# The same instructions in another order on every engine, in the prefix and own stages

**Profiler page.** How to read it: one execution, slowest core, us unless ns; L and a number is a source line. 1 busy time by engine, 2 the same in 40 slices (tenths; PEclk the granted TensorE clock), 3 DMA queues, 4 the chain that set the end, 5 groups by cost and what they waited for, 6 DMA issues and landing times.

```text
span 450.4 us, 8217 instructions; the slowest of 8 cores (439.9 to 450.4 us)
## 1 busy us (share of the span) xinstructions
PE 431.5 (96%) x3148; PEld 396.7 (88%) x3148; DVE 345.3 (77%) x636; ACT 279.7 (62%) x505; POOL 47.2 (10%) x82
## 2 busy tenths in 40 slices
PE   4989999999999999999999999999999999999994
PEld 1789999899999879888589999999999999999993
DVE  4988877877969896976376779887878778778783
ACT  4778656668756966757545667555555556556543
POOL 0013132222211231200002100000000000000001
PEclk9999999999999996999689999999999999999998
DMA  8994234636322221212924655555555555555102
GB/s 195 313 317 156 90 141 141 188 99 229 141 95 89 100 95 46 96 52 91 335 90 131 225 153 187 189 187 183 178 179 184 183 183 183 183 185 187 48 0 93
DMA packets 19972, 69.15 MB, mean 154 GB/s; under 512 B 2219, under 2 KB 2526, under 8 KB 19934
## 3 DMA queue, kind: packets, MB, share of 16 engines
q1 hardware_dynamic: 16190, 55.26, 38.1%
q0 software_dynamic: 3600, 13.11, 8.2%
q10 hardware_dynamic: 144, 0.26, 0.2%
HBM read 67.57 MB, written 1.05 MB: 152 GB/s over the span
## 4 chain that ended last, share of the span: by engine, by line
PE 80%; DMA 8%; ACT 4%; DVE 3%; SPq 2%; issue 2%; POOL 0%; DVEq 0%; ACTq 0%
PE kx_ps L592 9%; PE kx_ps L594 9%; PE kx_ps L593 8%; PE own_ps L592 8%; PE own_ps L594 7%; PE own_ps L593 7%; DMA x_cols_raw<-in_x_cols 4%; PE r_ps L592 4%; PE r_ps L594 4%; PE r_ps L593 4%; PE a_ps L592 4%; PE a_ps L594 4%; PE a_ps L593 4%; DMA x_rows_raw<-in_x_rows 2%; PE own_ps L747 2%
## 5 line engine op out<-in xcount | busy, mean ns | idle before, releaser
L1292 DVE TENSOR_TENSOR w_split<-w_raw,w_split 128x1024 fp32r<-128x1024 f32 x92 | 111.8, 1217 | 13.8 <-ACT w_split L983 13.5
L983 ACT ACTIVATE w_split<-w_raw 128x1024 fp32r<-128x1024 f32 x92 | 95.9, 1046 | 2.6 <-DMA w_raw<-in_stream 2.5
L592 PE MATMUL own_ps<-h_hi,w_split 128*128 128x258 f32 (+1 forms) x320 | 91.8, 287 | 1.1 <-issue 1.1
L594 PE MATMUL own_ps<-h_hi,w_split 128*128 128x258 f32 (+1 forms) x320 | 91.2, 285 | 0.0
L593 PE MATMUL own_ps<-h_lo,w_split 128*128 128x258 f32 (+1 forms) x320 | 91.2, 285 | 0.0
L592 PEld LDWEIGHTS own_ps<-h_hi,w_split 128*128 128x128 f32 x320 | 60.4, 189 | 2.4 <-issue 1.7
L593 PEld LDWEIGHTS own_ps<-h_lo,w_split 128*128 128x128 f32 x320 | 60.4, 189 | 0.5
L594 PEld LDWEIGHTS own_ps<-h_hi,w_split 128*128 128x128 f32 x320 | 60.2, 188 | 0.0
L1237 ACT ACTIVATE conv_gate<-gate_scaled,params 128x256 f32<-128x256 f32 x22 | 13.2, 602 | 36.1 <-DVE gate_scaled L1698 36.1
L593 PE MATMUL kx_ps<-w_split,gated_hi 128*128 128x512 f32 x88 | 34.8, 395 | 0.0
L594 PE MATMUL kx_ps<-w_split,gated_lo 128*128 128x512 f32 x88 | 34.8, 395 | 0.0
(11 more groups left out here) (391 smaller groups left out, 1136.8 us busy)
## 6 DMA issues: line engine op xcount, KB each, us to landing
w_raw<-in_stream SPq DMA_DIRECT2D x92, 512.0 KB, 3.6
x_cols_raw<-in_x_cols POOLq DMA_DIRECT2D x12, 512.0 KB, 5.5
x_rows_raw<-in_x_rows POOLq DMA_DIRECT2D x12, 512.0 KB, 4.8
x_own<-in_x_own SPq DMA_DIRECT2D x4, 384.0 KB, 7.0
wkl_raw<-in_wkl SPq DMA_DIRECT2D x4, 272.0 KB, 15.8
x_rows_raw<-in_x_rows SPq DMA_DIRECT2D x2, 512.0 KB, 17.9
x_cols_raw<-in_x_cols SPq DMA_DIRECT2D x2, 256.0 KB, 12.8
x_cols_raw<-in_x_cols SPq DMA_DIRECT2D x1, 512.0 KB, 18.8
```

The costliest lines, as they stand in the source:

```text
L592: pe.matmul(dst, lhs[0], rhs[0], start=first, stop=False, skip_group_check=check)
L594: return pe.matmul(dst, lhs[1], rhs[0], start=False, stop=last, skip_group_check=check)
L983: act.activation(w_parts[slot(n)][0], w_raws[slot(n)][:], ACT.Copy).then_inc(sem("w_hi"), 1)
L1292: dve.tensor_tensor(lo, w_raws[slot(n)][:], hi.bitcast(F32), ALU.subtract).then_inc(sem("w_lo"), 1)
```

**Old kernel.**

- time, median of 3 runs: 452.45 us (451.8 to 485.78)
- span of the profiled execution, slowest core: 450.4 us
- spans of its eight cores: 439.9 to 450.4 us
- TensorE products busy: 431.5 us (96%), 3148 instructions
- TensorE weight loads busy: 396.7 us (88%)
- VectorE busy: 345.3 us (77%)
- ScalarE busy: 279.7 us (62%)
- GpSimd busy: 47.2 us (10%)
- chain that ended last: TensorE 80%, DMA 8%, ScalarE 4%, VectorE 3%

**Task.**

```python
def reference(x, positions, norm1_w, w_in, gla_gk_w2, gla_gk_b, gla_norm_w, swa_sinks,
              w_out, norm2_w, w_up, conv_w, conv_b, w_down, final_norm_w):
    for l in range(DEPTH):                      # DEPTH = 1
        h = rms_norm(x, norm1_w[l])
        z = h @ w_in[l]
        g_q, g_k, g_v, g_r, g_low, s_q, s_k, s_v = jnp.split(z, offsets, axis=-1)
        o_gla = gla_mixer(g_q, g_k, g_v, g_r, g_low, ...)   # gated linear attention, 4 heads, a recurrent state
        o_swa = swa_sink_mixer(s_q, s_k, s_v, positions, ...)  # window of 128, rotary positions, sinks
        x = x + jnp.concatenate([o_gla, o_swa], axis=-1) @ w_out[l]
        x = x + conv_ffn(rms_norm(x, norm2_w[l]), w_up[l], conv_w[l], conv_b[l], w_down[l])
    return rms_norm(x, final_norm_w)
```

**Change tried.** The names in the four lists of `ORDER` are the same; their order differs. Names move by one to a few places in nearly every line. Among them: in the queue of loads, `wkl0` and `cols0a` come earlier and `w_0` later; `window` comes much earlier; on TensorE `KXc`, `KXb` and `KXa` of some tiles change places, `k0` goes ahead of `KXc_0` and `low` behind `KXd_0`, `vA` ahead of `pv1`, and `turn`, `span` and `rope` steps move by one place; after `KXa_13` only `KXb_13` and `KXc_13` change places, so that the list from `pv2` on is as it was. No instruction is added or removed. The diff, cut to the loads, to TensorE and to the end of ScalarE's list:

```diff
     "sp": """
-        params pos consts own0 own1 own2 own3 w_0 wkl0 w2 w_1 cols0b cols0a w_2 wlow w_3 wkl1 rows0 wkl2 cols1
-        wkl3 rows1 masks w_4 w_5 w_6 window w_7
+        pos params consts own0 own1 wkl0 own2 own3 w2 w_0 cols0a w_1 window cols0b w_2 rows0 wkl1 wlow
+        w_3 wkl2 cols1 wkl3 w_4 masks rows1 w_5 w_6 w_7
...
     "pe": """
-        posb rstd sk sv sq0 sq1 Ka_0 Kb_0 rope_sq0 Ka_1 rope_sq1 rcol lowT_0 Kb_1 pre_0 sq2 sq3 rope_sk lowT_1
-        cum_0 low pre_1 KXc_0 KXb_0 KXa_0 KXd_0 k0 rope_sq3 cum_1 Ka_2 score1_0 Kb_2 KXa_1 KXc_1 KXb_1 svT0
...
-        pre_8 Ka_9 span0 cum_8 Kb_9 vB turn0 KXc_8 KXa_8 lowT_9 KXb_8 KXd_8 pre_9 turn10 Ka_10 Kb_10 cum_9 pv1
-        vA KXc_9 KXa_9 lowT_10 KXb_9 KXd_9 pre_10 score2_0 Ka_11 score2_1 Kb_11 pv0 cum_10 lowT_11 pre_11 span1
-        KXc_10 KXa_10 KXb_10 KXd_10 span2 cum_11 Ka_12 Kb_12 span3 KXc_11 KXb_11 KXa_11 KXd_11 lowT_12 turn20
-        pre_12 span4 Ka_13 span5 cum_12 Kb_13 turn21 lowT_13 KXb_12 pre_13 KXc_12 span6 KXa_12 span7 cum_13
-        KXd_12 span8 KXa_13 KXc_13 KXb_13 KXd_13 pv2 vC S0 S1 intra0 gla0 intra1 gla1 osum0 osum1 win0 win1
-        spread0 win2 spread1 win3 part0 part1
+        posb rstd sk sv sq0 sq1 Ka_0 rope_sq0 Kb_0 Ka_1 rcol lowT_0 rope_sq1 Kb_1 pre_0 sq2 sq3 rope_sk
+        lowT_1 cum_0 pre_1 k0 KXc_0 KXb_0 KXa_0 KXd_0 low rope_sq3 cum_1 Ka_2 score1_0 Kb_2 KXc_1 KXb_1
...
+        KXc_7 turn11 KXb_7 KXa_7 lowT_8 KXd_7 pre_8 Ka_9 span0 cum_8 Kb_9 vB turn0 KXb_8 KXa_8 lowT_9
+        KXc_8 KXd_8 pre_9 turn10 Ka_10 Kb_10 cum_9 vA pv1 KXb_9 KXa_9 KXc_9 lowT_10 KXd_9 pre_10
+        score2_0 Ka_11 score2_1 Kb_11 pv0 cum_10 lowT_11 span1 pre_11 KXc_10 KXa_10 KXb_10 KXd_10 span2
+        cum_11 Ka_12 Kb_12 KXc_11 span3 KXb_11 KXa_11 lowT_12 turn20 KXd_11 pre_12 span4 Ka_13 span5
+        cum_12 Kb_13 turn21 lowT_13 KXb_12 pre_13 KXc_12 span6 KXa_12 span7 cum_13 KXd_12 span8 KXa_13
+        KXb_13 KXc_13 KXd_13 pv2 vC S0 S1 intra0 gla0 intra1 gla1 osum0 osum1 win0 win1 spread0 win2
+        spread1 win3 part0 part1
...
     "act": """
...
-        cum_12 Kb_13 lowT_13 turn21 pre_13 ghi_13 w_18 cum_13 sums pv2 vC w_19 silu w_20 S0 S1 w_21 osq0 mix
-        osq1 orst0 orst1 w_22 mixhi0 mixhi1 w_23
...
+        ghi_13 cum_13 w_18 sums vC pv2 w_19 silu w_20 S0 S1 mix w_21 osq0 osq1 orst0 orst1 w_22 w_23
+        mixhi0 mixhi1
```

More of the change, by code:

```diff
@@ L134 @@
     "pe": """
-        posb rstd sk sv sq0 sq1 Ka_0 Kb_0 rope_sq0 Ka_1 rope_sq1 rcol lowT_0 Kb_1 pre_0 sq2 sq3 rope_sk lowT_1
-        cum_0 low pre_1 KXc_0 KXb_0 KXa_0 KXd_0 k0 rope_sq3 cum_1 Ka_2 score1_0 Kb_2 KXa_1 KXc_1 KXb_1 svT0
-        lowT_2 KXd_1 pre_2 k1 q1 cum_2 Ka_3 Kb_3 KXc_2 rope_sq2 lowT_3 KXb_2 KXa_2 KXd_2 pre_3 q0 score0 cum_3
-        Ka_4 Kb_4 score1_1 lowT_4 KXa_3 pre_4 KXb_3 KXc_3 KXd_3 r1 Ka_5 Kb_5 cum_4 r0 svT2 lowT_5 KXc_4 pre_5
-        KXa_4 gk KXb_4 KXd_4 Ka_6 cum_5 Kb_6 r2 KXb_5 KXa_5 KXc_5 KXd_5 svT1 lowT_6 r3 pre_6 Ka_7 v1 Kb_7 cum_6
@@ L140 @@
-        v0 lowT_7 KXb_6 KXc_6 pre_7 KXa_6 KXd_6 v2 cum_7 v3 Ka_8 Kb_8 KXc_7 turn11 KXb_7 KXa_7 lowT_8 KXd_7
-        pre_8 Ka_9 span0 cum_8 Kb_9 vB turn0 KXc_8 KXa_8 lowT_9 KXb_8 KXd_8 pre_9 turn10 Ka_10 Kb_10 cum_9 pv1
-        vA KXc_9 KXa_9 lowT_10 KXb_9 KXd_9 pre_10 score2_0 Ka_11 score2_1 Kb_11 pv0 cum_10 lowT_11 pre_11 span1
-        KXc_10 KXa_10 KXb_10 KXd_10 span2 cum_11 Ka_12 Kb_12 span3 KXc_11 KXb_11 KXa_11 KXd_11 lowT_12 turn20
-        pre_12 span4 Ka_13 span5 cum_12 Kb_13 turn21 lowT_13 KXb_12 pre_13 KXc_12 span6 KXa_12 span7 cum_13
@@ L145 @@
-        KXd_12 span8 KXa_13 KXc_13 KXb_13 KXd_13 pv2 vC S0 S1 intra0 gla0 intra1 gla1 osum0 osum1 win0 win1
-        spread0 win2 spread1 win3 part0 part1
+        posb rstd sk sv sq0 sq1 Ka_0 rope_sq0 Kb_0 Ka_1 rcol lowT_0 rope_sq1 Kb_1 pre_0 sq2 sq3 rope_sk
+        lowT_1 cum_0 pre_1 k0 KXc_0 KXb_0 KXa_0 KXd_0 low rope_sq3 cum_1 Ka_2 score1_0 Kb_2 KXc_1 KXb_1
+        KXa_1 svT0 lowT_2 KXd_1 pre_2 k1 q1 cum_2 Ka_3 Kb_3 KXa_2 KXb_2 KXc_2 rope_sq2 lowT_3 KXd_2
+        pre_3 q0 score0 cum_3 Ka_4 score1_1 Kb_4 KXb_3 lowT_4 KXa_3 pre_4 KXc_3 KXd_3 r1 Ka_5 svT2 Kb_5
@@ new lines @@
+        cum_4 r0 KXa_4 lowT_5 KXc_4 pre_5 gk KXb_4 Ka_6 KXd_4 cum_5 Kb_6 r2 KXb_5 svT1 KXc_5 KXa_5 KXd_5
+        lowT_6 r3 pre_6 Ka_7 Kb_7 v1 cum_6 v0 KXc_6 lowT_7 KXb_6 pre_7 KXa_6 KXd_6 v2 cum_7 v3 Ka_8 Kb_8
+        KXc_7 turn11 KXb_7 KXa_7 lowT_8 KXd_7 pre_8 Ka_9 span0 cum_8 Kb_9 vB turn0 KXb_8 KXa_8 lowT_9
+        KXc_8 KXd_8 pre_9 turn10 Ka_10 Kb_10 cum_9 vA pv1 KXb_9 KXa_9 KXc_9 lowT_10 KXd_9 pre_10
+        score2_0 Ka_11 score2_1 Kb_11 pv0 cum_10 lowT_11 span1 pre_11 KXc_10 KXa_10 KXb_10 KXd_10 span2
@@ L147 @@
+        cum_11 Ka_12 Kb_12 KXc_11 span3 KXb_11 KXa_11 lowT_12 turn20 KXd_11 pre_12 span4 Ka_13 span5
+        cum_12 Kb_13 turn21 lowT_13 KXb_12 pre_13 KXc_12 span6 KXa_12 span7 cum_13 KXd_12 span8 KXa_13
+        KXb_13 KXc_13 KXd_13 pv2 vC S0 S1 intra0 gla0 intra1 gla1 osum0 osum1 win0 win1 spread0 win2
+        spread1 win3 part0 part1
     """.split(),
     "act": """
-        square0 h0 h1 square1 h2 square2 square3 w_0 wkl0 h3 w_1 cols_0 rstd w_2 w_3 sk wkl1 w2 rows_0 wkl2
-        cols_1 wkl3 sq0 sine sq1 Kb_0 w_4 gate_w lowT_0 rcol w_5 rows_1 Kb_1 pre_0 w_6 ghi_0 sq2 sq3 lowT_1
@@ L151 @@
[L151 to L155, removed]
@@ L156 @@
-        turn10 levels2 cum_9 rows_10 Kb_10 vA cols_11 pv1 lowT_10 pre_10 ghi_10 rows_11 pv0 Kb_11 cum_10 lowT_11
-        cols_12 pre_11 ghi_11 exp2 cum_11 rows_12 Kb_12 levels3 cols_13 lowT_12 turn20 pre_12 ghi_12 rows_13
-        cum_12 Kb_13 lowT_13 turn21 pre_13 ghi_13 w_18 cum_13 sums pv2 vC w_19 silu w_20 S0 S1 w_21 osq0 mix
-        osq1 orst0 orst1 w_22 mixhi0 mixhi1 w_23
+        square0 h0 h1 square1 wkl0 h2 square2 square3 w_0 h3 w_1 cols_0 rstd w_2 rows_0 wkl1 sk w_3 w2
+        cols_1 wkl2 sq0 wkl3 sine w_4 sq1 rows_1 Kb_0 w_5 lowT_0 rcol pre_0 gate_w sq2 w_6 Kb_1 ghi_0
@@ new lines @@
+        sq3 lowT_1 cum_0 pre_1 w_7 w_8 ghi_1 cols_2 lowb cum_1 rows_2 cols_3 Kb_2 svT0 lowT_2 w_9 pre_2
+        ghi_2 w_10 rows_3 cum_2 Kb_3 cols_4 w_11 lowT_3 pre_3 ghi_3 cum_3 rows_4 Kb_4 exp0 lowT_4 cols_5
+        pre_4 w_12 w_13 ghi_4 rows_5 cum_4 Kb_5 svT2 cols_6 lowT_5 pre_5 ghi_5 gk cum_5 exp1 rows_6 Kb_6
+        w_14 w_15 cols_7 lowT_6 w_16 svT1 pre_6 rows_7 ghi_6 w_17 cum_6 v1 Kb_7 lowT_7 pre_7 v0 cols_8
+        ghi_7 cum_7 v2 rows_8 diff v3 cols_9 Kb_8 levels0 turn11 lowT_8 pre_8 ghi_8 cum_8 rows_9 turn0
@@ L160 @@
+        Kb_9 vB cols_10 lowT_9 levels1 pre_9 ghi_9 turn10 levels2 cum_9 rows_10 Kb_10 vA cols_11 pv1
+        lowT_10 pre_10 levels3 ghi_10 rows_11 pv0 Kb_11 cum_10 lowT_11 pre_11 cols_12 ghi_11 exp2 cum_11
+        rows_12 cols_13 Kb_12 lowT_12 turn20 pre_12 ghi_12 rows_13 cum_12 Kb_13 turn21 lowT_13 pre_13
+        ghi_13 cum_13 w_18 sums vC pv2 w_19 silu w_20 S0 S1 mix w_21 osq0 osq1 orst0 orst1 w_22 w_23
+        mixhi0 mixhi1
     """.split(),
     "dve": """
-        pos posb h_lo0 h_lo1 w_0 h_lo2 rstd h_lo3 w_1 wkl0 cols_0 w_2 newton sv wkl1 w_3 tables cols_1 wkl2 wkl3
@@ L163 @@
[L163 to L172, removed]
+        pos posb h_lo0 h_lo1 h_lo2 w_0 rstd h_lo3 w_1 wkl0 cols_0 w_2 newton w_3 sv tables wkl1 wkl2
@@ new lines @@
+        wkl3 cols_1 w_4 sine Kb_0 rope_sq0 rope_sq1 rows_0 w_5 pre_0 w_6 Kb_1 glo_0 rows_1 cum_0 rope_sk
+        pre_1 gate_w k0 cols_2 glo_1 w_7 low rope_sq3 w_8 cum_1 rows_2 score1_0 Kb_2 w_9 pre_2 cols_3
+        glo_2 w_10 cum_2 lowb q1 Kb_3 k1 cols_4 rows_3 rope_sq2 pre_3 q_first glo_3 q0 score0 cum_3 w_11
+        Kb_4 score1_1 pre_4 cols_5 r1 w_12 glo_4 w_13 Kb_5 cum_4 rows_4 cols_6 r0 pre_5 glo_5 rows_5 gk
+        cum_5 Kb_6 r2 cols_7 w_14 w_15 norm0 pre_6 w_16 r3 glo_6 rows_6 Kb_7 cum_6 w_17 norm1 pre_7
@@ new lines @@
+        glo_7 cols_8 rows_7 cum_7 levels0 mult Kb_8 cols_9 times0 pre_8 rows_8 glo_8 span0 cum_8 levels1
+        Kb_9 levels2 cols_10 rows_9 pre_9 glo_9 levels3 cum_9 Kb_10 times1 cols_11 rows_10 pre_10
+        score2_0 glo_10 score2_1 Kb_11 cum_10 times2 span1 pre_11 cols_12 glo_11 span2 rows_11 cum_11
+        norm2 span3 Kb_12 cols_13 rows_12 times3 pre_12 span4 glo_12 span5 cum_12 Kb_13 rows_13 pre_13
+        span6 glo_13 span7 cum_13 span8 sums w_18 w_19 w_20 w_21 mix oms0 ogate0 oms1 onewt0 ogate1
@@ L173 @@
+        onewt1 omix0 omix1 omixlo0 w_22 w_23 omixlo1
     """.split(),
```

**Predicted.** TensorE was taken to bound the kernel, so order could move only waits and clock. From 452.45 us, 3.4 + 0.5 and about 1 us (4.9 in all) came off, giving 447.5 us, likely 441.5 to 454.5.

**Effect.** New time over old: 1.0107, so slower.

The changed kernel takes 455.21 us (median of 21 runs, 451.46 to 465.15) against 450.11 us (21 runs, 447.41 to 485.78): it is slower by 1.07%, ratio 1.0107, 95% interval [1.0081, 1.0134]. In some executions of either kernel the cores of a whole die run slower together; the times here are medians of all runs with these among them, while ratios and figures taken over the cores of several runs leave them out, so that 18 of 21 runs of the changed kernel count there and, of the experiments in their order, 8 of 10, 3 of 5, 6 of 10, 1 of 4, 10 of 10 and 6 of 11.

What follows compares the result with a forecast made beforehand.

Steps and rivals of the forecast that it cites:

- The waits offer little: TensorE's waits over the kernel: largest 5.2 us, for the constants at the start, behind the same loads as before.
- the earlier keys' weights and columns: Loads at the start moved ahead in the queue: predicted to save 0.5 us of TensorE's waits.
- The first dip: Core 4's clock loss between 169 and 180 us, among prefix tiles: expected gone on most cores, saving 3.4 us.
- two dips less one: Core 4's clock losses at 169-180 and 214-230 us, 8.6 us together; no longer both on one core, about 1 us gained.
- The other side: Strongest counter-case: TensorE waits 0.6 us each in several tiles, or a third 5.2 us dip: 458 us; no separate chance.
- The 452.45 us I started from: Time of the kernel before, from which the prediction subtracted its 4.9 us gain.

**Why the prediction was wrong.**

It forecast 447.5 us, a gain, and no more than 454.5 us; the kernel went from 450.11 to 455.21 us.

The main cause of the outcome is the new order of the first 60 us. With that part alone the kernel took 457.01 us (1.0162 of before); with all the rest new and that part as before it took 449.51 us (1.0005). Within it the largest piece is one small step of the first prefix tile, the low-rank part, which ScalarE and VectorE now make behind a weight chunk and, on ScalarE, also a block of rows. TensorE waits for it for 1.0 to 1.9 us on the eight cores (mean 1.6), and behind the wait the clock falls to 0.57 to 0.82 at 40 to 44 us on six of them. On core 4 the fall costs 4 x 0.43 = 1.7 us, on the mean of eight 1.3 us. With that step alone put back the second tile's running sum came forward by 3.0 us on the median core and by 2.7 us on the mean, and the mean adds up: 1.1 us less of idle time from the first prefix product on (a wait of 0.6 us came up in its place), 1.3 us of clock, and 0.3 us at the first prefix product, by which the two executions differ. With the loads of the keys' weights put back too, the kernel took 449.64 us (0.9976 of before, interval 0.9936 to 1.0015).

How much of the time each piece carries is less sure than how much of the start. Put into the kernel before one by one, the late low-rank step made it 1.0031 of before (1.0004 to 1.0058) and the early keys' weights 1.0018 (0.9969 to 1.0068), together under half of the whole change's 1.0107.

Point by point:

- "The waits offer little; the earlier keys' weights and columns give 0.5 us." This step failed, in sign and in size. I compared the order of the loads ahead of the constants and stopped there. The first quarter of the keys' weights now comes ahead of the last two tiles of the core's own rows, and ScalarE, walking its list, splits it (0.94 us on core 4) ahead of them. In the kernel before that one move put the first projection off by 2.0 us, of which 1.1 were left at the second tile; in time, at 1.0018 of before, it is not told from nothing. The low-rank step I did not price at all, since before it caused no wait. A row of waits tells what an order costs now, not how close the next step is to being late.
- "The first dip goes on most cores, 3.4 us less." This step was half right. In the traced execution the dip is indeed gone from all cores between 162 and 180 us, where before three of eight had it; one execution shows little here, as with the new later order and the old start four of eight dip, with both pieces put back three, and with the old later order and only the low-rank step late none. The clock over many runs shows more. With the new order of the later part alone its mean over the cores of 8 runs is 0.9942, against 0.9916 over 14 runs of the kernel before, which is about 1.2 us on the mean core (an estimate), where I had forecast 3.4 us for the slowest. That gain is used up: from 60 to 160 us TensorE idles 1.6 to 1.7 us more in the new order, and the new fall at 40 us costs 1.3 us, so that in the changed kernel the mean clock is 0.9914 again. What decides whether a core dips late is open.
- "The slowest core gains what it loses by two dips less one." This reading failed too. From before to after the median core went from 442.4 to 447.9 us and the mean of the slowest from 447.8 to 452.9 us: the distance between them (5.4 and 5.0 us) stayed, and all cores moved. With both pieces put back it shrinks to 1.9 us (445.2 and 447.1 us).
- The other side was named rightly, as a wait for a split part and a dip more, but priced as a rare case of 458 us. It was the actual one, at 455.2 us: one longer wait at the first tile, and a fall of the clock that costs 1.7 us on six cores, not 5.2 us on one.
- The 452.45 us I started from was a median of 3 runs; 21 runs give 450.11. That took 2.3 us off the room for a gain before any change was made.

Two pieces stay open. Of the 1.5 us of the start that neither edit brought back, 0.6 us are a wait for VectorE, which still has a weight chunk ahead of the first rotation; the other 0.9 us are there at the first prefix product and no run tells which of the other moved loads and splits makes them. And the start alone came out slower (1.0162 of before) than the whole change (1.0107); it rests on three runs, and the intervals overlap.

**What to carry to other kernels.**

When only the order changes, list for each small step on which the bound engine waits what now stands ahead of it on the helping engines, and add their durations from the rows: here 1.06 + 1.05 + 1.06 us came ahead of 0.27 us on ScalarE and 1.23 us ahead of 0.23 us on VectorE, and the new place of these steps was to be seen in the full diff. Do it first in the stretch where buffers are empty and loads still arrive, as there is no lead yet to absorb a late step (here 5.1 of 5.5 us were lost before 60 us). Compare the medians and the fastest of all cores, since the slowest core alone showed 450.4 against 449.7 us for a kernel that is 1% slower. And read a dip of the clock from the mean over many runs, not from one execution, and count what the same order adds in waits.

**What the runs showed of the hardware.**

The clock can fall after a short wait. In the changed kernel waits of 1.0 to 1.9 us ahead of the first transpose were followed by a fall on six cores of eight, with the same products before and behind it. The length of the wait alone does not decide: core 3 waited 1.0 us and fell to 0.57, core 7 waited 1.9 us and kept 1.00. With the low-rank step served first (a wait of 0.6 us) no core of eight fell there, in either kernel that had it. At the lower level the products are stretched: on core 4 of the changed kernel a product of 128x272 starts 0.13 us after the last one at 37 us, with the full clock, and 0.23 us after it at 42 us.

The Trainium skill, in TensorE: Matmul & The Clock Gate, Part 1, says of this clock that "the default state is throttled, and activity releases the throttle". This case agrees in the main: on core 4 the stretch from 36 to 40 us has TensorE busy for 2.59 us and the next one 0.57 of the full clock, and from 44 us on, with TensorE busy for 7.87 of 8 us, it is 1.00 again. Core 7, busy for 2.42 us from 36 to 40 us, kept 1.00.
